# Weights' high and low parts placed 64 bytes above the remainder by 2048 that all streamed activations share

### What does this kernel compute?

```python
h = rmsnorm(x, g_ffn_pre[l])
gate, up = jnp.split(h @ w_ffn_in[l], 2, axis=-1)        # 1024 -> 2 x 2816
f = (jax.nn.silu(gate) * up) @ w_ffn_out[l]              # 2816 -> 1024
x = x + rmsnorm(f, g_ffn_post[l])
...
def sq_relu_mlp(h, w1, w2):                              # 1024 -> 4096 -> 1024
    return jnp.square(jax.nn.relu(h @ w1)) @ w2
```

### Which lines change?

Unused tensors are put between others. Those of 16 and 496 floats stand ahead of `w_hi` and behind `w_lo`, so that the two lie 64 bytes higher and all behind them as before, 2048 bytes further on. Those of 352 and 368 floats stand ahead of the `h` tensors of the first and of the second block, whose addresses then leave the remainder of `in_hi` by 2048 (before, they left 640 and 576 more). The scratch that the compiler sets aside in SBUF for DMA descriptors is cut to 4096 bytes, which makes the room.

```diff
         self.stage = sb(ctx, "stage", [P, STAGES, TILE])
+        sb(ctx, "aside", [P, 16])
         self.w_hi = sb(ctx, "w_hi", [P, SPLITS, TILE], F32R)
         self.w_lo = sb(ctx, "w_lo", [P, SPLITS, TILE], F32R)
+        sb(ctx, "aside", [P, 496])
         self.squares = sb(ctx, "squares", [P, 2, S])
...
                 most = max(n for _, n in FF_HALVES)
+                sb(space, "aside", [P, 352])
                 self.h_hi1 = sb(space, "h_hi", [P, most, S], F32R)
                 self.h_lo1 = sb(space, "h_lo", [P, most, S], F32R)
...
             most = max(n for _, n in FF2_HALVES)
+            sb(space, "aside", [P, 368])
             self.h_hi2 = sb(space, "h_hi", [P, most, S], F32R)
             self.h_lo2 = sb(space, "h_lo", [P, most, S], F32R)
...
-    nc = bacc.Bacc("TRN2", target_bir_lowering=False, num_devices=1)
+    nc = bacc.Bacc("TRN2", target_bir_lowering=False, num_devices=1, dynamic_dma_scratch_size=4096)
```

### What did one profiled run look like?

How to read it: one execution, slowest core, us unless ns; L and a number is a source line. 1 busy time by engine, 2 the same in 40 slices (tenths; PEclk the granted TensorE clock), 3 DMA queues, 4 the chain that set the end, 5 groups by cost and what they waited for, 6 DMA issues and landing times.

```text
span 3224.1 us, 35390 instructions
## 1 busy us (share of the span) xinstructions
PE 3016.8 (94%) x14000; PEld 2446.1 (76%) x14000; DVE 1642.7 (51%) x2781; ACT 1251.2 (39%) x2072; POOL 128.2 (4%) x116
## 2 busy tenths in 40 slices
PE   7988998999989899989999898999999987999999
PEld 6766777788866778777888676778888865788887
DVE  6663555434456554554334576554434457554342
ACT  4565434323235554343222444434423323343141
POOL 1001000000010000000000100000000012000000
PEclk8998999999988999999999898999999987999999
DMA  3112311332221123113332122321232222123222
GB/s 124 39 33 86 108 56 53 105 98 92 97 68 39 37 73 112 59 52 99 98 97 93 65 95 77 104 79 47 91 102 94 98 98 85 40 86 101 95 96 81
DMA packets 78357, 261.99 MB, mean 81 GB/s; under 512 B 8944, under 2 KB 15472, under 8 KB 77552
## 3 DMA queue, kind: packets, MB, share of 16 engines
q1 hardware_dynamic: 77472, 258.25, 24.6%
q10 hardware_dynamic: 720, 1.48, 0.1%
HBM read 257.59 MB, written 2.10 MB: 81 GB/s over the span
## 4 chain that ended last, share of the span: by engine, by line
PE 79%; DVE 12%; ACT 5%; issue 2%; DMA 1%; POOL 0%; DVEq 0%; ACTq 0%; SPq 0%; POOLq 0%
PE bank L1038 21%; PE bank L1041 21%; PE bank L1039 21%; PE bank L1153 3%; PE bank L1169 3%; DVE w_lo L1510 2%; DVE xT L1549 2%; PE bank L1160 2%; PE bank L1033 2%; PE bank L1035 2%; PE bank L1034 2%; PE bank L1076 2%; DVE in_lo L1538 1%; PE bank L1062 1%; DVE wide L1546 1%
## 5 line engine op out<-in xcount | busy, mean ns | idle before, releaser
L1510 DVE TENSOR_TENSOR w_lo<-stage,w_hi 128x1024 fp32r<-128x1024 f32 (+3 forms) x480 | 579.5, 1214 | 976.6 <-ACT w_hi L1196 974.9
L1038 PE MATMUL bank<-in_hi,w_hi 128*128 128x512 f32 (+1 forms) x2400 | 945.9, 394 | 28.4 <-DVE w_lo L1510 11.0
L1041 PE MATMUL bank<-in_lo,w_hi 128*128 128x512 f32 (+1 forms) x2400 | 932.1, 388 | 20.5 <-DVE in_lo L1538 13.8
L1039 PE MATMUL bank<-in_hi,w_lo 128*128 128x512 f32 (+1 forms) x2400 | 929.0, 387 | 0.0
L1196 ACT ACTIVATE w_hi<-stage 128x1024 fp32r<-128x1024 f32 (+3 forms) x480 | 492.7, 1034 | 1008.3 <-PE bank L1041 940.9
L1038 PEld LDWEIGHTS bank<-in_hi,w_hi 128*128 128x128 f32 x2400 | 463.3, 193 | 127.7 <-issue 22.1
L1041 PEld LDWEIGHTS bank<-in_lo,w_hi 128*128 128x128 f32 x2400 | 461.1, 192 | 120.6 <-DVE in_lo L1538 23.3
L1039 PEld LDWEIGHTS bank<-in_hi,w_lo 128*128 128x128 f32 x2400 | 463.1, 193 | 92.2 <-issue 4.7
L1038 PE MATMUL bank<-h_hi,w_hi 128*128 128x512 f32 x864 | 340.8, 394 | 0.0
L1041 PE MATMUL bank<-h_lo,w_hi 128*128 128x512 f32 x864 | 339.8, 393 | 0.0
L1039 PE MATMUL bank<-h_hi,w_lo 128*128 128x512 f32 x864 | 337.7, 391 | 0.0
(11 more groups left out here) (261 smaller groups left out, 3095.8 us busy)
## 6 DMA issues: line engine op xcount, KB each, us to landing
stage<-weights_dram SPq DMA_DIRECT2D x446, 512.0 KB, 3.5
mem_stage<-memT_dram SPq DMA_DIRECT2D x48, 128.0 KB, 2.7
stage<-weights_dram SPq DMA_DIRECT2D x16, 256.0 KB, 2.5
stage<-weights_dram SPq DMA_DIRECT2D x10, 384.0 KB, 3.0
stage<-weights_dram SPq DMA_DIRECT2D x8, 416.0 KB, 3.1
xT<-xT_dram SPq DMA_DIRECT2D x4, 512.0 KB, 7.5
v_mem<-memT_dram SPq DMA_DIRECT2D x2, 1024.0 KB, 4.9
outT_dram<-xT SPq DMA_DIRECT2D x2, 1024.0 KB, 5.1
```

The costliest lines, as they stand in the source:

```text
L1038: pe.engine.matmul(out, hi[:, j, cols], src_hi[:, p.src0 + c, 0:p.width], start=first, stop=False)
L1039: pe.engine.matmul(out, lo[:, j, cols], src_hi[:, p.src0 + c, 0:p.width], start=False, stop=False)
L1041: mm = pe.engine.matmul(out, hi[:, j, cols], src_lo[:, p.src0 + c, 0:p.width], start=False, stop=last)
L1510: dve.engine.tensor_tensor(t.w_lo[:, r, 0:n], t.stage[:, s, 0:n], t.w_hi[:, r, 0:n].bitcast(F32), ALU.subtract).then_inc(dve.up(sig.w_lo, ...
```

### How fast was the old version?

| what | before |
|---|---|
| time, median of 2 runs | 3232.68 us (3230.95 to 3234.42) |
| the profiled execution: its own time; its span | 3225.42 us; 3224.1 us |
| TensorE matmul busy, share of the span | 3016.8 us, 94% |
| VectorE, ScalarE busy | 1642.7 us, 51%; 1251.2 us, 39% |
| chain of waits, share of TensorE | 79%, of it lines 1038, 1041 and 1039 with 21% each |
| mean granted clock | 0.955 |
| matmuls of lines 1038, 1039, 1041 that stream in_hi or in_lo | 3 x 2400 |
| the same that stream h_hi or h_lo | 3 x 864 |
| stretch 1500 to 1580 us: TensorE busy, matmuls, clock | 80.00 us, 353, 1.00 |

### Faster or slower?

The kernel now needs 1.1% more time.

| what | before | after |
|---|---|---|
| time, median of 2 runs | 3232.68 us | 3272.47 us (3267.81 to 3277.12) |
| ratio | | 1.0111, 95% interval 1.0081 to 1.0141 |
| span of the profiled execution | 3224.1 us | 3275.8 us |
| mean granted clock | 0.955 | 0.954 |

The account below looks back on a forecast made before the run. The prediction took TensorE to bound the kernel; 10.8 us from h getting in's distance plus 29 us from the continued trend made 40 us, giving 3193 us, 8 times in 10 between 3120 and 3236 us.

Parts of the forecast that it names:

- what bounds the kernel: In the stretch of the table, TensorE was said to bound the kernel, busy 80.00 of 80.00 us at full clock.
- only the distance from one matmul's start to the next can move: On TensorE: no instruction, transfer or wait changes, only addresses, so time can change through the start-to-start distance alone.
- the distance follows the placement: For 512-column products: weights level with the stream give 13.4 ns extra, 64 bytes from it 15.9, 128 bytes 20.0.
- aligning h with the weights pays: Products streaming h, both blocks: giving h the distance of in saves 1,056 x 6.6 ns + 1,536 x 2.5 ns = 10.8 us.
- If the trend goes on it takes another 2 to 5 ns off every product matmul: Product matmuls with weights 64 bytes above the stream: 3 ns less each was taken, over about 9,700, for 29 us.
- The expected 29 us of gain: Product matmuls dense at full clock: about 9,700 of them, each taken to save 3 ns, 29 us in all.
- Its count of 9,700 matmuls: Product matmuls said to run dense at full clock, about 9,700, used to size the 29 us gain.
- The prediction's own other case, that 13.4 ns is a floor: Product matmuls cannot go below 13.4 ns extra, so only the 10.8 us come, 3222 us; no separate chance given.
- the way to slower: In pays 7,200 x 2.5 ns = 18 us more against 4 us less elsewhere, 3247 us; slower by over 2%: chance 0.03.
- a fixed cost read as independent of the columns: Every matmul at full clock, 512 or 256 columns, was said to carry a fixed 13.4 ns beyond its columns.

### Why was the prediction wrong?

The prediction said 3193 us, with 3120 to 3236 us as the range; it was 3272.47 us.

**The main cause.** At full clock the distance from the start of a 512-column fp32r matmul to the next is 13.6 ns more than the 213.3 ns of its columns (this is the extra) when its weights and its streamed activations share the remainder of their addresses by 512, and 20.0 ns more when the weights lie 64 bytes higher (a difference of 64). The change moved 6,300 matmuls from the first to the second, those that stream `in_hi` and `in_lo` (called in here), and 1,534 on the h of the second block from 15.6 to 20.0 ns. With the weights alone put back, and all else of the change kept, the kernel took 3224.68 us and these matmuls 13.6 ns again. With weights and activations both 64 bytes higher, the weights thus at the changed kernel's very addresses, it was 13.6 ns too and 3229.46 us. So it is the difference, and not the place, the scratch or the activations' own address. Worked out from the distances the loss is 45 us; the medians differ by 39.8 us, and at the same mean granted clock of 0.954 single runs of the two kernels differ by 47 to 48 us.

**Right: what bounds the kernel, and that only the distance from one matmul's start to the next can move.** TensorE's busy time rose by 50.2 us in a span longer by 51.7 us; no other engine's moved by over 2 us.

**Right: the distance follows the placement, and aligning h with the weights pays.** It was put at 10.8 us. Done alone, it took h from 233.3 and 229.2 to 226.4 ns in the stretches read, which over all of its matmuls is 10.6 us; the medians show 7.1 us (ratio 0.9972, interval 0.9954 to 0.999), and single runs at the same mean granted clock 10 to 11 us. In the change itself none of this came, since h was aligned with in and not with the weights: both were 64 bytes away from them.

**Wrong: "If the trend goes on it takes another 2 to 5 ns off every product matmul".** This is the step that failed. The prediction had three points, weights 128 bytes below the stream with 20.0, 64 below with 15.9 and level with 13.4 ns, drew a line through them, and went on to 64 above. But the curve comes back, since the effect is periodic. With the slots of the weights laid at eight differences, the extra was 14.0, 20.1, 19.0 and 16.2 ns at 0, 64, 128 and 192 bytes, and the same four again from 256 to 448, to 0.1 ns. By that period "128 below" and "64 below" are 128 and 192 above, and 0 is the bottom of the curve. The expected 29 us of gain were, by the distances, 40 us of loss on in alone. Its count of 9,700 matmuls was near enough: 8,888 with 512 columns and 470 with 256 were found at full clock. The prediction's own other case, that 13.4 ns is a floor, had the floor right: no placement tried had a mean under 13.3 ns. But it took the floor to hold at 64 above, too, and got 3222 us.

**Wrong: the way to slower was taken too small.** It said that the cost may depend on the distance and not on its sign, let in pay what the second block's h paid, 2.5 ns more, and got 3247 us, which lies above its own range. The measured rise was 6.4 ns, a value beyond any that the prediction had allowed for in.

**The answer stood in the trace before.** In the second block's memory products the activations are the loaded side, and by their allocation they lie 64 bytes above the streamed weights by remainder by 512. This pair of the timeline before is 40 starts apart:

```profile
2717.39 0.39 PE L1034 MATMUL bank<-w_lo,mem_hi 128*128 128x512 f32 x1
...
2726.72 0.40 PE L1035 MATMUL bank<-w_hi,mem_lo 128*128 128x512 f32 x1
```

9.33/40 = 233.3 ns, just what the changed kernel has wherever it streams in or h. In the changed kernel the two sides of these memory products share the remainder, and they went at 226.7 ns: the one stage whose difference went from 64 to 0 became faster. The prediction looked at the places where the weights lay at or below the stream, and not at the one stage where the loaded side lay where the change puts it.

**Wrong: a fixed cost read as independent of the columns.** 512 and 256 columns both had about 13.4 ns where weights and stream are level, and it was taken as one number. That the two agree there is chance. At difference 64 the extra is 20.0 ns with 512 columns and 8.3 ns with 256. So the change did make the 256-column matmuls faster, 113.1 against 120.0 ns in the stretch shown, but there are only 470 of them at full clock, and they give back 2 us.

**Open.** The finer picture is not settled. With the low weights alone 64 bytes higher, all three distances rose, to extras of 15.9, 22.2 and 15.1 ns, though only one matmul in three used them. These three stand behind the matmuls of high weights by high activations, low by high and high by low. With the low activations alone 64 bytes below, it was 15.0, 16.0 and 16.1 ns. And one and the same difference does not give one and the same extra: on the second block's h before, all at 448, the three means were 18.4, 12.6 and 15.8 ns, and of the 1,054 matmuls on the first block's h, all at 384, half had 16 to 17 ns and half 24 to 25 ns, 20.0 ns in the mean. Which load meets which stream, which of the two waits, and what else decides between such values, these runs do not tell.

### What carries over to other kernels?

Where TensorE has no pause, measure the distance from start to start and compare it with the columns' time. If it differs between stages that do the same work, list the addresses of both operands by remainder, and put weights and streamed activations where the difference is that of the fastest stage. Do not go on along a line through such points, since the effect was periodic here; look for a stage that already has the difference in question, or make the slots of one tensor lie at different remainders, so that one execution gives the whole curve. The best place depends on the number of streamed columns, so tune it for the matmuls that hold most of the time. Before differences of some 10 us in 3.2 ms are read from single times, set the mean granted clocks beside them.

### What did the runs show of the hardware that was not expected?

- The 512-column extra repeats with the difference of the addresses every 256 bytes: 14.0, 20.1, 19.0, 16.2 ns at 0, 64, 128, 192, and 14.1, 20.1, 19.0, 16.3 ns at 256, 320, 384, 448.
- With 256 columns the order of the places is another one: 12.9, 8.7, 12.5, 9.6 ns at the first four.
- With activations loaded and weights streamed, the distance was 233.3 ns where the loaded side lay 64 bytes above the streamed one and 226.7 ns where both shared the remainder, as with the sides the other way round.
- At half clock the mean extra is within 0.1 ns of zero at a difference of 64 as well as of 0. Placement is worth nothing there.
- A tensor of 16 unused floats ahead of the weights costs 1.5% of a kernel of 3.2 ms: 3224.68 against 3272.47 us, with the same 16 floats behind the weights and ahead of them.
- The time of one kernel follows the mean granted clock from run to run, by some 2.4 us for each 0.001: 3217.19 us at 0.956 and 3236.27 us at 0.947 with the weights put back.
